# A gated scan: where a gate is loaded and multiplied, and which queue issues a spill

## What was changed

The load of zs is issued behind the corner pieces of step 0 instead of ahead of them. VectorE multiplies by the gate behind `block5` and `block6_t` of step 0 instead of ahead of them. ScalarE squares behind the second evictions of step 0 and behind the issues of half of step 1's corner pieces; the other half is issued behind the squares. The spill of yfm is issued by SyncE, behind the loads of DT and DB for step 2, instead of by ScalarE behind its corner pieces for step 2.

```diff
--- before.py
+++ after.py
@@ -827,6 +827,9 @@
                 if t + 1 < NCH:
                     for q in range(4):
                         load_inverse(t + 1, q)
+                if t == 1:
+                    sp_.wait_ge(yn_ready, KB)
+                    sp_.dma_start(y_dram, yfm[:, :]).then_inc(y_spilled, 16)
                 if t >= NCTX:
                     for q in range(4):
                         load_scores(t, q)
@@ -1686,7 +1689,6 @@
                                        ACT.Identity).then_inc(y_taken, 1)
             barrier(act, 2)
 
-            act.dma_start(v3(zs, KB), zg_dram[0:KB].rearrange("b p n -> p b n")).then_inc(back_loaded, 16)
             act.wait_ge(gates_full, 4)
             gate_rows((6, 7), bank[3])
 
@@ -1731,15 +1733,19 @@
                 act.wait_ge(at_stored[s], 16 * 6)
             for q in range(4):
                 load_corners(0, q)
+            act.dma_start(v3(zs, KB), zg_dram[0:KB].rearrange("b p n -> p b n")).then_inc(back_loaded, 16)
             act.wait_ge(xb_stored, 64)
             act.wait_ge(xv_stored, 64)
             for q in range(4):
                 corner(0, q, p5_full)
+            for q in range(4):
+                corner(0, q, p6_full)
+            for q in range(2):
+                load_corners(1, q)
             for b in range(KB):
                 act.wait_ge(v_ready, b + 1)
                 act.activation(blk(zs, b), blk(yfm, b), ACT.Square).then_inc(q_ready, 1)
-            for q in range(4):
-                corner(0, q, p6_full)
+            for q in range(2, 4):
                 load_corners(1, q)
 
             def norm_root(n, src, dst, scale):
@@ -1764,9 +1770,6 @@
                 if t + 2 < NCH:
                     for q in range(4):
                         load_corners(t + 2, q)
-                if t == 0:
-                    act.wait_ge(yn_ready, KB)
-                    act.dma_start(y_dram, yfm[:, :]).then_inc(y_spilled, 16)
 
 
             for b in range(KB):
@@ -2358,12 +2361,12 @@
             for q in range(4):
                 key_rows(0, q)
             split(JOB["wout"].u0 - 1)
+            for part in (block5, block6_t):
+                for q in range(4):
+                    part(0, q)
             dve.wait_ge(back_loaded, 16)
             for b in range(KB):
                 dve.tensor_tensor(blk(yfm, b), blk(yfm, b), blk(zs, b), ALU.mult).then_inc(v_ready, 1)
-            for part in (block5, block6_t):
-                for q in range(4):
-                    part(0, q)
             dve.wait_ge(v_ready, KB)
             for b in range(KB):
                 if b % 4 == 0:
```

## The computation

```python
def ssd_out_norm(y, z, g):
    v = (y.reshape(bsz, n, SSD_DINNER) * silu(z)).astype(float32)
    v = v.reshape(bsz, n, SSD_GROUPS, SSD_DINNER // SSD_GROUPS)
    v = v * rsqrt(mean(v * v, axis=-1, keepdims=True) + EPS)
    return v.reshape(bsz, n, SSD_DINNER) * g

def gdn_scan(...):      # per chunk
    sol = triangular_solve(tmat, rhs, lower=True, unit_diagonal=True)
    ...
    def step(S, inp):
        v_new = u_i - einsum('bhqk,bhkv->bhqv', w_i, S)
        S_next = S * d_i[..., None, None] + einsum('bhqk,bhqv->bhkv', kd_i, v_new)
        o = einsum('bhqk,bhkv->bhqv', qd_i, S) + einsum('bhij,bhjv->bhiv', qk_i, v_new)
        return S_next, o
```

## The kernel as it stood

| | |
|---|---|
| time, median of 3 runs | 2527.21 us (2524.04 to 2527.45) |
| time of the profiled execution | 2524.44 us |
| its span | 2522.6 us |
| TensorE busy | 2317.0 us (92%) |
| VectorE busy | 1368.2 us (54%) |
| ScalarE busy | 1015.7 us (40%) |
| share of the chain that ended last | PE 76%, DVE 10%, ACT 5%, DMA 4%, issue 3% |

### Profiler output for the unedited kernel

One profiled execution on the slowest core, in us unless ns is written; L12 is line 12 of the kernel. 1 busy time (PEld: TensorE's weight loads), 2 busy tenths in 40 slices (PEclk: granted clock), 3 DMA queues, 4 the chain that ended last, 5 costly groups with the idle time before them and its releaser, 6 DMA issues.

```text
span 2522.6 us, 31195 instructions
## 1 busy us (share of the span) xinstructions
PE 2317.0 (92%) x12406; PEld 1844.6 (73%) x12406; DVE 1368.2 (54%) x2165; ACT 1015.7 (40%) x1687; POOL 148.7 (6%) x108
## 2 busy tenths in 40 slices
PE   3899899978679898999998899999999899999997
PEld 2788787734468786888887658888888657888885
DVE  8567684469667634544455654434344564434445
ACT  3445556623442734233255354223234354322222
POOL 0000000000000010000031301000002301000002
PEclk8989999976699998999999999999999999999998
DMA  6232524621354322222232102222323101232322
GB/s 241 101 117 101 192 84 145 206 51 38 73 147 104 141 95 82 98 96 100 93 107 75 59 1 93 100 99 94 101 88 112 59 26 59 92 101 92 100 95 81
DMA packets 124481, 248.34 MB, mean 98 GB/s; under 512 B 58097, under 2 KB 58865, under 8 KB 123569
## 3 DMA queue, kind: packets, MB, share of 16 engines
q1 hardware_dynamic: 106320, 234.02, 27.9%
q10 hardware_dynamic: 18016, 12.33, 1.6%
HBM read 221.13 MB, written 25.17 MB: 98 GB/s over the span
## 4 chain that ended last, share of the span: by engine, by line
PE 76%; DVE 10%; ACT 5%; DMA 4%; issue 3%; SPq 1%; ACTq 1%; POOL 0%; DVEq 0%
PE bank L1264 18%; PE bank L1265 18%; PE bank L1266 18%; PE bank L942 4%; DMA raw<-in_s_qkvx 2%; DVE cacc L2071 2%; PE bank L1096 2%; PE bank L1426 1%; PE bank L1415 1%; PE bank L941 1%; PE bank L392 1%; PE bank L394 1%; PE bank L393 1%; DMA modw<-in_w_mod 1%; DVE smal L2612 1%
## 5 line engine op out<-in xcount | busy, mean ns | idle before, releaser
L1718 ACT ACTIVATE whi<-raw 128x1024 fp32r<-128x1024 f32 (+1 forms) x267 | 277.8, 1041 | 926.7 <-PE bank L1266 922.3
L1264 PE MATMUL bank<-ahi,whi 128*128 128x512 f32 x1152 | 454.7, 395 | 8.9 <-DVE alo L2475 5.9
L1265 PE MATMUL bank<-alo,whi 128*128 128x512 f32 x1152 | 450.6, 391 | 0.0
L1266 PE MATMUL bank<-ahi,wlo 128*128 128x512 f32 x1152 | 450.3, 391 | 0.0
L2355 DVE TENSOR_TENSOR wlo<-raw,whi 128x1024 fp32r<-128x1024 f32 (+1 forms) x267 | 327.5, 1226 | 133.4 <-ACT whi L1718 133.0
L1264 PE MATMUL bank<-bhi,whi 128*128 128x512 f32 x736 | 286.6, 389 | 0.0
L1265 PE MATMUL bank<-blo,whi 128*128 128x512 f32 x736 | 286.4, 389 | 0.0
L1266 PE MATMUL bank<-bhi,wlo 128*128 128x512 f32 x736 | 286.3, 389 | 0.0
L1264 PEld LDWEIGHTS bank<-ahi,whi 128*128 128x128 f32 x1152 | 217.7, 189 | 60.0 <-issue 11.3
L1265 PEld LDWEIGHTS bank<-alo,whi 128*128 128x128 f32 x1152 | 217.7, 189 | 46.1 <-issue 1.4
L1266 PEld LDWEIGHTS bank<-ahi,wlo 128*128 128x128 f32 x1152 | 217.6, 189 | 45.6
(11 more groups left out here) (428 smaller groups left out, 3744.3 us busy)
## 6 DMA issues: line engine op xcount, KB each, us to landing
raw<-in_s_gu SPq DMA_DIRECT2D x88, 512.0 KB, 3.2
raw<-in_s_qkvx SPq DMA_DIRECT2D x34, 512.0 KB, 4.8
late_modw<-in_w_mod SPq DMA_DIRECT2D x32, 512.0 KB, 3.8
raw<-in_s_up SPq DMA_DIRECT2D x32, 512.0 KB, 3.3
raw<-in_s_down SPq DMA_DIRECT2D x32, 512.0 KB, 3.2
raw<-in_s_dn SPq DMA_DIRECT2D x32, 512.0 KB, 3.3
raw<-in_s_win SPq DMA_DIRECT2D x24, 512.0 KB, 3.2
raw<-in_s_zg SPq DMA_DIRECT2D x16, 512.0 KB, 4.0
```

The lines of the kernel that those rows point to most:

```text
L1264: pe.matmul(out, w_hi, x_hi, start=start, stop=False)
L1265: pe.matmul(out, w_hi, x_lo, start=False, stop=False)
L1266: return pe.matmul(out, w_lo, x_hi, start=False, stop=stop)
L1718: act.activation(whi[u % 2][:, 0:width[u + 2] * P], raw[u % 2][:, 0:width[u + 2] * P], ACT.Identity).then_inc(hi_ready, 1)
```

## Timing with the edit

The kernel needs nearly the same time, 0.25% less.

| | before | after |
|---|---|---|
| time, median of 20 runs each, in turns | 2524.01 us (2518.77 to 2528.76) | 2517.48 us (2510.06 to 2525.9) |
| ratio, 95% interval | | 0.9975 (0.9967 to 0.9982) |
| profiled execution, its span | 2524.44 us, 2522.6 us | 2518.29 us, 2516.5 us |
| TensorE, VectorE, ScalarE busy | 2317.0, 1368.2, 1015.7 us | 2329.1, 1361.7, 1017.0 us |

The kernel is faster by 0.25%: by the ratio 6.3 us of 2524.01 (4.5 to 8.3 by the interval), by the two medians 6.5. TensorE's busy time is 12 us longer in the faster kernel's trace.

The account below looks back on a forecast made before the run. The changed span was taken as a chain of small TensorE corner products waiting for small loads and evictions, nothing near peak. Gains of 1 + 4.5 = 5.5 us took 2527.21 to about 2521.7 us, 8 times in 10 within 2517 to 2527.

Parts of the forecast that it names:

- Step 1, the spill: Corner product's wait for the last DB pieces: spill issued behind them shortens 7.97 us by 5 at most, counted as 4.5.
- What queues behind the spill: Values and blocks issued after the spill: needed some 20 us later, output gating later still, so they wait for nothing.
- Step 0, the gate: Load of zs behind the corner pieces: first corners 3.5 to 5 us earlier, most given back, about 1 us kept.

## Review

### Why the prediction was right, and where it was not

The main cause is the place of the spill. In the kernel before, ScalarE issued the 2 MB spill at 719.68 us, while SyncE was still issuing the last three DB pieces (719.13 to 720.87), 16 KB loads that TensorE's second corner product for step 2 needs (corner products are the 32-row products that put the triangular inverse of a step together). TensorE then waited 7.97 us for them. Issued behind them, the spill leaves a wait of 2.63 us. With the spill moved alone the kernel took 2517.52 us against 2521.79 before (ratio 0.9976, 0.9966 to 0.9986), nearly the ratio of the whole change (0.9975); with the gate moved alone the ratio was 1.0 (0.9986 to 1.0014) and the wait 7.86 us again.

**The sum.** A gain of 5.5 us was forecast, 4.5 from the spill and 1 from the gate, and 6.3 (4.5 to 8.3) measured. The time, 2517.48, lies near the lower end of the range forecast, mostly because the kernel before itself came to 2524.01 over 20 runs instead of 2527.21 over the first 3. That the gain came out so close is in part luck: the gate's 1 us is not shown, and some 2 us of the traces' gain lie at a wait that the forecast did not have.

**Step 1, the spill.** Forecast: the wait of 7.97 us for the DB pieces shrinks by 5 us at most, counted as 4.5. Measured: the wait was 7.97 and 7.86 us in the two traces with the spill ahead, and 2.63, 2.79, 2.56 and 3.55 in the four with it behind, on average 5.0 us less (7.9 less 2.9). Counted from the end of the issue of the last DB piece, the product began 7.28 and 4.14 us later with the spill ahead (in the second of these the issue itself took 3.34 us, against 1.74), and 1.91, 1.47, 1.83 and 1.46 us later with it behind. The mechanism and the size were right. The forecast spoke of the queue and of the order together; the order alone was enough. Issued by ScalarE as before but later, when the pieces had landed, the spill left a wait of 3.55 us and a ratio of 0.9972 (0.996 to 0.9983). The Trainium skill, "DMA: Bandwidth & Descriptors", section "Issuing engines are not separate DMA queues", says that transfers run on the same 16 DMA engines and interleave, whichever engine issued them. By that, another issuer at the same moment should leave the wait as it was, and the trace agrees as far as it goes: the DMA engines were 0.99 busy in the 7.8 us of the long wait, with the spill from ScalarE's queue and the pieces from SyncE's in flight together. That same change of issuer at the same moment was not tried, nor was the spill without the loads of VB (the values, four of 256 KB) that were in flight beside it.

**What queues behind the spill.** Forecast: it waits for nothing. That held in the changed kernel and in the one with all corner pieces ahead of the squares, where TensorE did not wait for these loads. It missed with the spill moved alone: there TensorE waited 2.48 us for DC pieces (what DB is for even steps) that SyncE issued behind the spill, and 1.93 us with the late spill on ScalarE's queue. The 28 pieces for step 3 took SyncE 15.2 us to issue before (730.87 to 746.07) and 15.5 with the gate moved alone; with the spill behind the DB pieces, and so nearer to these 28, they took 17.2 us in the changed kernel (727.50 to 744.69), 17.9 with all corner pieces ahead, 18.5 with the spill moved alone (726.77 to 745.30) and 20.2 with the late spill (719.13 to 739.35). The cost is smaller than what the spill's move saved: from the second half of `new_values` of step 0 to the second corner product for step 3's inverse it was 50.8 and 50.5 us with the spill ahead, and 42.7, 43.9, 42.8 and 45.4 with it behind.

**Step 2, not forecast.** The stretch after the spill's step, between the second corner products for the inverses of steps 2 and 3, shrank too: 24.81 and 24.98 us in the two traces with the spill ahead, 22.27, 23.19, 22.29 and 24.29 in the four with it behind, some 2 us on average. In the two, SyncE issued the 256 KB loads of QKD (the scores) beside ScalarE's last corner pieces (from 746.11 us on in the kernel before), and TensorE waited 2.50 and 1.77 us for corner pieces C; in the four the QKD loads came behind these pieces, and no such wait stood there. That may be what spared them, but no run isolated it. With the spill moved alone the wait of 2.48 us for other pieces took its place, and the stretch was shorter than before all the same, as the first half of `new_values` of step 1 took 2.05 us instead of 3.45. So a second gain seems to follow the spill's move, and how is open.

**Step 0, the gate.** Forecast: loading the gate behind the corner pieces and squaring later keeps about 1 us. The time with the gate moved alone neither shows nor excludes that (0.9986 to 1.0014 is 3.5 us to either side). The parts came as forecast or better: without the gate's load ahead of them, the first corner products ran 6.1 us earlier (676.65 to 670.58, where 3.5 to 5 were forecast), block 6's copies ended 7.4 us earlier (691.07 to 683.66, where 7 were forecast), and the square sums, TensorE's sums of what ScalarE squared, started 3.0 us earlier (690.70 to 687.67, where 1.7 were forecast). They were given back as forecast too: half of the next corner pieces are held behind the squares, and the product that needs them started at 697.33, before at 696.88. What the forecast lacked is what the hold does to TensorE. It stood idle for 3.77 us between the sums, the clock granted behind that averaged 0.65, and the last six sums took 4.17 us instead of 2.84; the step ended 1.4 us later than before, counted from the first transposes (40.58 against 39.17). With the gate moved alone the same wait was 1.87 us, the clock stayed at 1.00 and the sums at 2.84, and the step took 37.47. In the changed kernel SyncE issued eight loads of 256 KB from 689.97 us on, beside the held pieces (688.63 to 692.45), so these pieces may have met what the DB pieces met beside the spill; no run takes the two apart. The held pieces are not simply a slip either: with all of them issued ahead of the squares the wait vanished, the sums waited for the squares instead, and the ratio was 0.9979 (0.9967 to 0.9991), no better than the changed kernel's.

What stays open is whether the gate's move is worth 1 us or costs it: step 0 took 37.47 to 40.78 us in three executions with the same program for it, and 37.77 and 39.17 in two with the order of before.

### What to carry to other kernels

A large transfer that nobody is waiting for belongs behind the small ones that TensorE waits for; here that helped from either queue. Look at what else is still to be issued at that moment, not only at the transfers of its own queue. When a load is taken off the path, follow the chain to the next product that must wait for loads from the same issuer: here 6 us at the first corner product of the scan was gone within 30 us. Where a whole kernel varies by some us from run to run, price a change of one step in the trace, and in more than one execution.

### What the hardware showed that was not expected

- A short pause of TensorE can bring a cost on top of its own length. One of 3.77 us between the square sums was followed by a granted clock of 0.65 and 4.17 us for six products, one of 2.78 us (with the spill late on ScalarE's queue) by 0.62 and 4.54 us; one of 1.87 us left the clock at 1.00 and the six at 2.84 us. The length of the pause alone doesn't decide it: ahead of `new_values` of step 1, pauses of 2.79 us (with the spill moved alone) and 2.63 us (in the changed kernel) were followed by 2.05 and 3.37 us for the same 16 products.
- SyncE took longer to issue 16 KB loads soon after a 2 MB write had been issued, from either queue. Four took it 4.77 us when the write had gone out on ScalarE's queue 1.9 us before, 2.46, 3.45 and 3.29 us when it had gone out on SyncE's own queue some 4.7 us before, and 1.74 us, twice, when it was 11 us old. SyncE's 1 MB of VB loads was issued in the same stretch, its last load 3.8 us before these four in the two fast cases and 0.1 to 2.0 us in the others, and no run takes the write from these loads.
